# Output projection and feed-forward: plain fp32 in column tiles against fp32r halves

### What does this kernel compute?

```python
mix = concat([pooled, attn], -1) @ w_out             # 2048 x 2048
x = x + rmsnorm(mix, g_mix_post)
gt = rmsnorm(x, g_ffn_pre) @ w_gate                  # 2048 x 5632
c = conv_b + sum(ext(gt)[:, j:j + L] * conv_w[j] for j in range(3))
f = gelu(c) * (rmsnorm(x, g_ffn_pre) @ w_up)         # 2048 x 5632
x = x + rmsnorm(f @ w_down, g_ffn_post)              # 5632 x 2048
```

### What was edited?

From the output projection on, TensorE takes the raw weights as plain fp32, with the 70 rows of activations as the stationary operand in column tiles: rows 0 to 63 twice (one tile for each 256 columns of a block) and rows 38 to 69 four times (the two halves of both blocks of a pair). The splits of these weights and activations are gone, results lie on 128 partitions as six parts of 256 columns, and the sums of squares are added across partitions by a small matmul. A place is free when TensorE has used its pair. The places of the two rings become 8 more places, those of the "h" group 9, the "mix" group goes: 39 in all.

```diff
-SLOTS = {"page": 4, "h": 4, "wp": 2, "kT": 4, "v": 4, "raw": RAW, "mix": 2}
-FILL_AFTER = {"page": 4, "h": 12, "wp": 16, "kT": 23, "v": 31, "raw": 31, "mix": 31}
+SLOTS = {"page": 4, "h": 9, "w": 8, "wp": 2, "kT": 4, "v": 4, "raw": RAW}
+FILL_AFTER = {"page": 4, "h": 8, "w": 17, "wp": 25, "kT": 27, "v": 31, "raw": 31}
...
                 if j < 0:
-                    if turn_no:
+                    if s - RAW >= P_MIX:
+                        sp.wait_ge(pair_used, s - RAW + 1)
+                    elif turn_no:
                         sp.wait_ge(lo_ready, s - RAW + 1)
...
                 elif j >= FFN_RING:
-                    sp.wait_ge(lo_ready, s - FFN_RING + 1)
+                    sp.wait_ge(pair_used, s - FFN_RING + 1)
...
+            def top_rows(out, x, w, first, last):
+                for h in range(2):
+                    mm = pe.matmul(out[TOP * h:TOP * (h + 1)], x[:, 0:TOP], w[:, h * HALF:(h + 1) * HALF], start=first, stop=last)
+                return mm
+
+            def low_rows(out, q, x, w, first, last):
+                for h in range(2):
+                    j = 2 * q + h
+                    mm = pe.matmul(out[32 * j:32 * (j + 1)], x[:, LOW:ROWS], w[:, h * HALF:(h + 1) * HALF], start=first, stop=last)
+                return mm
...
-                            mm = product(bank_of((stage, c))[0:ROWS], h2_hi[:, k], h2_lo[:, k], w[e], k == 0, k == KT - 1)
-                    mm.then_inc(pair_used, 1)
+                        for e in range(2):
+                            top_rows(columns((stage, c), 0), h2[:, 2 * i + e], w[e], i == 0 and e == 0, False)
+                        for e in range(2):
+                            mm = low_rows(columns((stage, c), 1), e, h2[:, 2 * i + e], w[e], False, i == 7)
+                        mm.then_inc(pair_used, 1)
...
             def transpose_chunk(name, src):
                 out = open_bank(pe, name)
-                for j in range(CT):
-                    mm = pe.transpose(out[:, j * ROWS:(j + 1) * ROWS], src[:, j * P:(j + 1) * P], ident[0:ROWS, 0:ROWS])
+                for b in range(2):
+                    pe.transpose(out[:, b * P:(b + 1) * P], src[:, b * P:(b + 1) * P], ident)
+                for b in range(2):
+                    mm = pe.matmul(out[:, HALF + b * TOP:HALF + (b + 1) * TOP], src[:, HALF + b * P:HALF + (b + 1) * P], fold_e[:, :],
+                                   start=True, stop=True)
...
             def split_hi(s):
-                if s >= PAIRS:
+                if s >= P_MIX:
                     return
...
-                    if (stage, c) == ("down", NCH - 1) and i % 2 == 1:
-                        square_result(result(act, ("down", i // 2))[0:ROWS], i // 2, ssq4)
+                    if (stage, c, i) == ("down", NCH - 1, 7):
+                        for n in range(3):
+                            square_result(result(act, ("down", n)), ssq4[:, (0, 1, 4)[n]:(1, 2, 5)[n]])
```

More of the change, by code:

```diff
@@ L57 @@
 SQ = 7
+TOP = 64
+LOW = ROWS - 32
+HALF = NB // 2
 QUAD = 4
@@ L98 @@
 C_ALL = C_STACK + HC
+PARTS = ((0, 0), (1, 0), (0, 1), (0, 2), (1, 1), (0, 3))
+PARTS_FOR = (2, 3, 5, 6)
 def ffn_stages():
@@ L153, in build @@
         assert nc.sbuf_base - h_base == 8 * KT * XC
[L154 to L158, removed]
-        dT = at("dT", [P, NH, ROWS], a_base, 6144)
[L160 to L172, removed]
+        gain = at("gain", [P, 6, HALF], h_base, 0)
+        x2 = at("x2", [P, 6, HALF], h_base, 1536)
+        mix = at("mix", [P, KT, ROWS], h_base, 3072)
+        prob = at("prob", [ROWS, 2, SEQ], h_base, 4192)
+        probT = at("probT", [P, 2, 4 * ROWS], h_base, 5216)
+        inv_sum = at("inv_sum", [ROWS, 2, ROWS], h_base, 5776)
+        dT = at("dT", [P, NH, ROWS], a_base, 6144)
+        h2 = at("h2", [P, KT, ROWS], h_base, 3072)
+        g_sb = at("g_sb", [P, 2, NB], h_base, 4192)
+        u_sb = at("u_sb", [P, NB], h_base, 5216)
+        ext = at("ext", [P, CT, 2 + ROWS], h_base, 5728)
+        conv = at("conv", [P, CT, ROWS], h_base, 6016)
+        f_buf = at("f_buf", [P, CT, ROWS], h_base, 6296)
+        f = at("f", [P, 2, CT, ROWS], h_base, 6576)
+        spare["h"] = at("spare_h", [P, SLOTS["h"], 2 * NB], h_base, 7168)
         dec_x = sb("dec_x", [P, KT, DL])
@@ L220, in build @@
         var, root, newton, rstd = (sb(n, [P, 5]) for n in ("var", "root", "newton", "rstd"))
-        ssq2, ssq3, ssq4 = (sb(n, [ROWS, NN]) for n in ("ssq2", "ssq3", "ssq4"))
+        ssq2, ssq3, ssq4 = (sb(n, [P, 6]) for n in ("ssq2", "ssq3", "ssq4"))
+        row_var, row_root, row_half, factor, live = (sb(n, [P, 2]) for n in ("row_var", "row_root", "row_half", "factor", "live"))
+        keep = sb("keep", [P, 2])
+        fold2, fold4 = at("fold2", [P, P], a_base, 7680), at("fold4", [P, P], a_base, 7808)
+        fold_e, pick_tail = at("fold_e", [P, TOP], a_base, 7936), at("pick_tail", [P, 4], a_base, 8000)
+        g_tail = pT_dec[0:4].rearrange("p n c -> p (n c)").rearrange("p (z y) -> p z y", z=2)
         col = sb("col", [ROWS, 12])
@@ L320, in build @@
             plan(name, (i + 2) % 4)
[L321 to L324, removed]
+        plan(("mix", 0), 4, (pair_used, P_MIX_END + 4))
+        plan(("mix", 1), 5, (pair_used, P_MIX_END + 8))
+        plan(("mix", 2), 6, (pair_used, P_MIX_END + 8))
+        plan("live", 7)
+        plan("fold2", 7)
+        for i, (side, n) in enumerate(PARTS):
+            plan(("hT", i), n if side == 0 else (7, 4)[n])
+        plan("fold3", 7)
         stage_end = {stage: P_FFN + 8 * (n + 1) for n, stage in enumerate(ffn_stages())}
@@ L330, in build @@
             plan(("gT", c), 2)
+            plan(("tail", c), 7)
             plan(("uT", c), 3)
-        for n in range(NN):
-            plan(("down", n), 4 + n, (pair_used, PAIRS - 8 + 2 * n + 2))
+        plan(("down", 0), 4, (pair_used, PAIRS - 4))
+        plan(("down", 1), 5, (pair_used, PAIRS))
+        plan(("down", 2), 6, (pair_used, PAIRS))
+        plan("fold4", 7)
         def kv_tile(c, t):
@@ L380, in rope, with part, load_rows @@
             eng.drain()
[L382 to L391, removed]
+        def part(x, side, n):
+            return x[:, n if side == 0 else 4 + n]
+        def load_rows(eng, dst, src, lows, arrived):
+            for h in range(2):
+                eng.dma_start(dst[TOP * h:TOP * (h + 1), 0:4], src[0:TOP].rearrange("r (n h y) -> h r n y", n=NN, h=2)[h])\
+                    .then_inc(arrived, 16)
+            for j in range(4):
+                eng.dma_start(dst[32 * j:32 * (j + 1), 4:6],
+                              lows.rearrange("r (m q y) -> q r m y", m=2, q=4)[j]).then_inc(arrived, 16)
         def raw_slot(s):
@@ L468, in _ @@
                 store_convolution_state(c)
[L469 to L472, removed]
+            sp.wait_ge(y_ready, 1)
+            for j in range(4):
+                sp.dma_start(y_out[TOP:ROWS].rearrange("r (m q y) -> q r m y", m=2, q=4)[j],
+                             x_res[32 * j + TOP - LOW:32 * (j + 1), 4:6]).then_inc(y_stored, 16)
+            for m in range(2):
+                sp.wait_ge(y_ready, 2 + m)
+                for h in range(2):
+                    sp.dma_start(y_out[0:TOP].rearrange("r (n h y) -> h r n y", n=NN, h=2)[h, :, 2 * m:2 * m + 2],
+                                 x_res[TOP * h:TOP * (h + 1), 2 * m:2 * m + 2]).then_inc(y_stored, 16)
+            sp.wait_ge(y_stored, 128)
             for z in range(2):
-                sp.wait_ge(conv_stored[z], 32 * len(range(z, NCH, 2)))
+                sp.wait_ge(conv_stored[z], 64 * len(range(z, NCH, 2)))
         @block.tensor
@@ L486, in product, with arrival, columns, by_blocks @@
                 return pe.matmul(out, lo, w[0], start=False, stop=last)
+            def arrival(s):
+                arrived, turn_no, slot = raw_slot(s)
+                pe.wait_ge(arrived, 16 * (turn_no + 1))
+                return [slot[:, e * NB:(e + 1) * NB] for e in range(2)]
+            def top_rows(out, x, w, first, last):
+                for h in range(2):
+                    mm = pe.matmul(out[TOP * h:TOP * (h + 1)], x[:, 0:TOP], w[:, h * HALF:(h + 1) * HALF], start=first, stop=last)
+                return mm
+            def low_rows(out, q, x, w, first, last):
+                for h in range(2):
+                    j = 2 * q + h
+                    mm = pe.matmul(out[32 * j:32 * (j + 1)], x[:, LOW:ROWS], w[:, h * HALF:(h + 1) * HALF], start=first, stop=last)
+                return mm
+            def columns(name, side):
+                return bank_of(name)[:, side * HALF:(side + 1) * HALF]
+            def by_blocks(stage, blocks, first_k, last_k):
+                for n, k, x, w in blocks:
+                    top_rows(columns((stage, n // 2), n % 2), x, w, k == first_k and n % 2 == 0, k == last_k and n % 2 == 1)
+                for n, k, x, w in blocks:
+                    mm = low_rows(columns((stage, 2), n // 2), n % 2, x, w, k == first_k and n < 2, k == last_k and n >= 2)
+                mm.then_inc(pair_used, 1)
```

(234 more changed lines are left out.)

175 lines of the change are left out of this document (57 added, 118 removed).

### What did one profiled run look like?

One profiled execution on the slowest core, in us unless ns is written; L12 is line 12 of the kernel. 1 busy time (PEld: TensorE's weight loads), 2 busy tenths in 40 slices (PEclk: granted clock), 3 DMA queues, 4 the chain that ended last, 5 costly groups with the idle time before them and its releaser, 6 DMA issues.

```text
span 784.7 us, 10029 instructions; the slowest of 8 cores (772.5 to 784.7 us)
## 1 busy us (share of the span) xinstructions
PE 731.8 (93%) x3592; PEld 468.9 (60%) x3592; DVE 551.7 (70%) x596; ACT 471.6 (60%) x597; POOL 172.3 (22%) x165
## 2 busy tenths in 40 slices
PE   4999998999999799999699999999999999999995
PEld 3667785777776446674355566665656655555552
DVE  4833249312631627777888989999999997978786
ACT  6812137411441526676687777787777776766674
POOL 0003308032221301000033240504325040404040
PEclk9999999999999969999999999999999999999998
DMA  8843638379566779999999999999999999999992
GB/s 253 282 150 114 194 102 246 117 218 337 198 176 204 233 234 292 334 329 331 311 345 328 325 331 321 331 330 326 325 332 315 335 322 335 331 323 335 321 333 82
DMA packets 59288, 215.43 MB, mean 275 GB/s; under 512 B 7069, under 2 KB 7069, under 8 KB 58902
## 3 DMA queue, kind: packets, MB, share of 16 engines
q1 hardware_dynamic: 53704, 194.49, 76.1%
q0 software_dynamic: 5392, 20.29, 8.7%
q10 hardware_dynamic: 144, 0.02, 0.0%
HBM read 213.43 MB, written 1.34 MB: 274 GB/s over the span
## 4 chain that ended last, share of the span: by engine, by line
PE 52%; DMA 23%; DVE 8%; issue 7%; ACT 3%; DVEq 2%; SPq 1%; POOL 1%; POOLq 1%; ACTq 1%
PE ps L484 15%; PE ps L485 15%; PE ps L486 15%; DMA w_raw<-pairs 9%; DMA spare_h<-pairs 7%; DVE w_lo L1063 6%; DMA region_a<-xT 3%; DMA spare_wp<-pairs 2%; ACT w_hi L808 2%; DMA region_k<-vcache,idx 2%; PE ps L521 2%; DVEq L1353 1%; PE ps L579 1%; POOL region_k L1399 1%; PE ps L730 1%
## 5 line engine op out<-in xcount | busy, mean ns | idle before, releaser
L1063 DVE TENSOR_TENSOR w_lo<-w_raw,w_hi 128x1024 fp32r<-128x1024 f32 x168 | 210.2, 1266 | 169.5 <-ACT w_hi L808 165.7
L808 ACT ACTIVATE w_hi<-w_raw 128x1024 fp32r<-128x1024 f32 x168 | 176.4, 1058 | 189.2 <-PE ps L486 140.7
L484 PE MATMUL ps<-w_hi,h_hi 128*70 128x512 f32 x352 | 141.1, 401 | 9.1 <-DVE w_lo L1063 8.5
L484 PE MATMUL ps<-w_hi,hT_hi 128*128 128x512 f32 (+1 forms) x320 | 131.5, 411 | 14.2 <-DVE hT_lo L1085 10.7
L485 PE MATMUL ps<-w_lo,h_hi 128*70 128x512 f32 x352 | 138.9, 395 | 0.0
L486 PE MATMUL ps<-w_hi,h_lo 128*70 128x512 f32 x352 | 138.5, 393 | 0.0
L485 PE MATMUL ps<-w_lo,hT_hi 128*128 128x512 f32 (+1 forms) x320 | 128.4, 401 | 0.0
L486 PE MATMUL ps<-w_hi,hT_lo 128*128 128x512 f32 (+1 forms) x320 | 128.1, 400 | 0.0
L484 PEld LDWEIGHTS ps<-w_hi,hT_hi 128*128 128x128 f32 (+1 forms) x320 | 59.2, 185 | 42.4 <-issue 21.5
L484 PEld LDWEIGHTS ps<-w_hi,h_hi 128*70 128x70 f32 x352 | 49.2, 140 | 52.3 <-DVE w_lo L1063 24.2
L484 PE MATMUL ps<-w_hi,f_hi 128*70 128x512 f32 x176 | 70.1, 398 | 2.8 <-DVE w_lo L1063 2.5
(11 more groups left out here) (209 smaller groups left out, 951.8 us busy)
## 6 DMA issues: line engine op xcount, KB each, us to landing
w_raw<-pairs SPq DMA_DIRECT2D x168, 512.0 KB, 13.8
region_k<-pairs SPq DMA_DIRECT2D x40, 512.0 KB, 18.6
spare_h<-pairs SPq DMA_DIRECT2D x40, 512.0 KB, 18.5
spare_kT<-pairs SPq DMA_DIRECT2D x38, 512.0 KB, 18.5
region_v<-pairs SPq DMA_DIRECT2D x36, 512.0 KB, 18.8
spare_wp<-pairs SPq DMA_DIRECT2D x20, 512.0 KB, 18.6
spare_mix<-pairs SPq DMA_DIRECT2D x18, 512.0 KB, 19.1
region_a<-xT SPq DMA_DIRECT2D x8, 516.0 KB, 15.5
```

The lines of the kernel that those rows point to most:

```text
L484: pe.matmul(out, hi, w[0], start=first, stop=False)
L808: act.activation(w_hi[:, s % RING], slot, ACT.Copy).then_inc(hi_ready, 1)
L1063: dve.tensor_tensor(w_lo[:, s % RING], raw(s), w_hi[:, s % RING].bitcast(F32), ALU.subtract).then_inc(lo_ready, 1)
```

### How fast was the old version?

| what | before |
|---|---|
| median of 3 runs (lowest to highest) | 788.08 us (786.91 to 790.87) |
| profiled execution: own time / span of its slowest core | 786.52 / 784.7 us |
| spans of the 8 cores | 772.5 to 784.7 us |
| busy: TensorE, VectorE, ScalarE | 731.8, 551.7, 471.6 us |
| moved by DMA | 215.43 MB, mean 275 GB/s |
| VectorE low halves from w_raw | 168 instructions, 210.2 us |
| ScalarE high halves from w_raw | 168 instructions, 176.4 us |

### Faster or slower?

The kernel now needs 10.0% more time.

| | before | after |
|---|---|---|
| median (lowest to highest) | 787.5 us (784.65 to 790.87) | 866.45 us (865.13 to 945.92) |
| ratio, 95% interval | | 1.0997 [1.0966, 1.1029] |
| profiled execution: own time / slowest core | 786.52 / 784.7 us | 865.13 / 863.3 us |
| moved by DMA | 215.43 MB | 216.42 MB |

What follows compares the result with a forecast made beforehand. DMA was taken as the bound, with TensorE just level: last bytes at 767 us + 2 + 10 = 779 us, plus 2 us for an uneven core and 2 us from span to time, gives 783 us, 80% within 773 to 801 us.

Steps and rivals of the forecast that it cites:

- The bound before: Feed-forward, about 303 to 767 us: DMA engines full at 1.6 us a pair, so removing splits can't shorten it.
- TensorE's cost of a pair: Feed-forward after the change: eight matmuls in three rounds of 0.43 to 0.47 us, 1.3 to 1.4 us a pair.
- The sums: TensorE's end: start near 393 us, 264 pairs at 1.33 us, about 23 us of transposes, done near 769 us.
- the 23 us of transposes: Feed-forward on TensorE: about 23 us for transposes, added to 264 pairs at 1.33 us.
- The late start: Feed-forward start: 13 more loads ahead move the last mix pair from 363 to near 384 us, start near 393 us.
- The tail: After the last matmul: some 2 us longer, for three squares in a row and a matmul adding squares across partitions.
- The gain hoped for at the end: End of the feed-forward: without splits TensorE could finish about 2 us after the last bytes, which land near 767 us.
- The strongest way to the other side: Feed-forward: at 1.42 us a pair TensorE bounds it, ends near 793 us, kernel about 803 us; slower by over 0.5%: 0.30.

### Why was the prediction wrong?

The forecast was 783 us, within 773 to 801 us; the kernel took 866 us. The main cause: in the new form TensorE takes 1.58 us for a pair (two 128x512 weight blocks), of which 0.29 us go to two changes of tile shape. So TensorE, and no longer the loads, bounds the feed-forward, which grew from 398.5 to 446.6 us on core 0. Of the 83 us between forecast and measurement, about 71 lie in the feed-forward, 9 in its late start and 4 in the tail.

- **The bound before.** It was said that the DMA engines bound the feed-forward before, at 1.6 us a pair, so that freeing VectorE and ScalarE gains nothing there. That held. About 680 us of work of the two engines (VectorE 372, ScalarE 307) left the kernel, and the loads were no faster for it even when TensorE nearly kept up: with the tiles of four pairs grouped by shape and the output projection's loads put first, the loads ended about 467 us after the first matmul of the output projection (near 762 us), against 465 us before (near 768 us), on core 0.
- **TensorE's cost of a pair: the step that failed.** The forecast had eight matmuls in three rounds (matmuls side by side in tiles) at 0.43 to 0.47 us and counted 1.33 us a pair, taken from 32 matmuls in tiles of one shape. The round was right, 0.43 us, with tiles side by side. Left out was what lies between: each pair changes from 64-row to 32-row tiles and back, and each change costs 0.14 to 0.15 us; the trace shows that the new shape's weights are loaded only when the old shape's matmuls have run out. Three rounds and two changes are 1.58 us, as measured. With the changes halved the feed-forward got 38 us shorter (446.6 to 408.4 us), with them quartered 57 us (389.7 us), with the same matmuls, loads and bytes. Before, six matmuls took 1.4 us a pair, under the 1.6 us of a load. The Trainium skill, TensorEngine Tiling (Array Packing), section Tiling Modes, states that "Changing tiling mode (not just tile) drains the TensorE"; the trace agrees, with 0.14 to 0.15 us as its price here. A smaller miss of the same step: three rounds need both blocks of a pair in different tiles. In the last eight pairs of the output projection and of the feed-forward both blocks fall into the same two 32-row tiles, and such a pair takes 2.0 us.
- **The sums.** 393 us + 264 x 1.33 us + 23 us is 767 us and not the 769 us that was written, and with 1.42 us a pair it is 791 us and not 793 us; 2 us change nothing here. No run shows the 23 us of transposes as such. The feed-forward's 446.6 us less 256 pairs at 1.58 us and 8 at 2.0 us leave about 26 us for all else on TensorE.
- **The late start.** The forecast let the last output projection pair land near 384 us and the feed-forward start near 393 us. They came at 391 and 402 us. The direction was right: 13 more feed-forward loads stand ahead of that pair, and TensorE idled for part of 362 to 391 us. With these loads put behind, the feed-forward began 11 us earlier, counted from the start of the output projection, and kept its 447 us, so the end came 11 us earlier too. Under a TensorE bound a late start counts in full, as this shows; that it costs nothing under a DMA bound, since the loads go on, is argued and no run shows it. The other half of the 23 us by which the start was late is mostly TensorE again, which then runs from 302 to 381 us without a gap: 1.58 us a pair in place of 1.4, the eight pairs at 2.0 us, and whole-array matmuls that got longer beside the tiles. Besides, norm and residual take 8.6 us in place of 6.3 us from the start of the last output projection matmul to the first of the feed-forward. How these parts share the 12 us was not measured one by one.
- **The tail.** It was given 2 us more; it took 5.3 us more (13.8 against 8.5 us), with three squares and the sum across partitions in one chain after the last matmul. The gain hoped for at the end, TensorE done 2 us after the last bytes, never came, as it was still some 60 us behind them.
- **The strongest way to the other side** was named: tiles at 1.42 us a pair, TensorE as the bound, and 803 us. The mechanism, TensorE as the bound from a later start, was the right one, and its size too small: it had dearer rounds and no changes of shape. The range ended at 801 us and the time is 866 us.

With four pairs grouped and the loads reordered the kernel took 1.021 [1.0138, 1.0282] times the kernel before: together the two causes carry about 8 of the 10 per cent. Of the 16 us that remain (796.33 against 780.37 us on the same chip), the traces give 12, by the medians of the eight cores: the start of the feed-forward still 14 us late, a feed-forward 7 us shorter than before, and 5.3 us of tail. Some 4 us stay unexplained, since that chip had no trace of the kernel before.

### What carries over to other kernels?

In this kernel column tiles ran side by side at 0.43 us a round only while their shape stayed the same. Count the changes of shape per unit of work, and try to group all tiles of one shape before going to the next. When work moves to the engine that is near its limit, look at the margin first: here TensorE had 0.2 us a pair (1.4 of 1.6 us), and two changes of shape took 0.3. Prefetch for a later stage is paid by the stage that waits now: here that was 11 us, and with TensorE as the bound the later stage gave nothing back.

### What did the runs show of the hardware?

The matmuls beside the column tiles got longer too, as if they paid for a change of shape. The four matmuls of an attention head's output (probabilities times values), untouched by the change, take 0.84 us between fp32r matmuls before and 1.04 us between column tiles after. Chains of both kernels, before on core 0, after on core 6:

```profile
341.74 0.84 PE ps L740 x8
```

```profile
342.31 1.04 PE ps L798 x8
343.35 1.01 PE ps L532 x8
344.36 0.57 PE ps L539 x8
344.93 1.04 PE ps L808 x8
345.97 1.01 PE ps L532 x8
```

L808 after is L740 before; L798, which turns a head's probabilities, went the same way, from 0.84 or 0.85 us to 1.04 us. The two matmuls of a score (L689 before, L755 after), which follow L730 and L798 and so another matmul of the whole array, keep their 0.86 us.

And a DMA share of 0.98 to 1.00 doesn't show that DMA is the bound: it stood there at 315 GB/s with TensorE setting the pace. Neither do a high rate and a long time from issue to landing. They were 325 GB/s and 19.4 us before and 315 GB/s and 6.1 us after. But with four pairs grouped (and the loads in the order of the changed kernel) they were 331 GB/s and 18.4 us from 420 to 760 us, while TensorE had no gap in all that time and, on core 0, started its last matmul at 785.6 us, some 20 us after the last bytes. What tells the bound is whether TensorE idles, and how long after the last bytes it ends.
